# First two pairs of each feed-forward block as classical products on un-normalised input

### What does this kernel compute?

```python
def rmsnorm(x, g):
    y = x * lax.rsqrt(jnp.mean(x * x, axis=-1, keepdims=True) + EPS)
    return y * g
def modulate(x, g, shift, scale):
    return rmsnorm(x, g) * (1 + scale[..., None, :]) + shift[..., None, :]
def conv_ffn(h, w_up, conv_w, conv_b, w_down):
    u = dwconv_centered(h @ w_up, conv_w, conv_b)     # 3 taps along the tokens
    g, v = jnp.split(u, 2, axis=-1)
    return (jax.nn.silu(g) * v) @ w_down
# in each layer:
x = x + mod[5] * conv_ffn(modulate(x, norm_ffn_g[l], mod[3], mod[4]), *ffn)
```

### Which lines change?

For the first two pairs of each block (HEAD = 2) the gate and value tiles are computed as classical products: eight k-steps, three matmuls each, in two column halves, 96 matmuls a pair. Their input is x times the gain, not yet multiplied by the norm's reciprocal root. VectorE multiplies each tile by that row afterwards (`head_scale`), and the pads carry the shift, so that the convolution's bias absorbs it. The sums of squares and the norm's broadcast sit inside the first two head tiles. The fourth head tile waits for the last normalisation, which reads the same bank. Strassen products start with the third pair, and their first ten are ordered by FIRST. The token halves in the last tiles of both output projections and in both norms are gone. The second layer's un-normalised input lies in four tiles of its own.

```diff
+HEAD = 2
+FIRST = ((2, 2), (1, 2), (2, 3), (1, 3), (5, 2), (6, 2), (3, 2), (7, 2), (5, 3), (4, 2))
+HEAD_COL = (0, P, FF, FF + P)
...
         if p == 0:
-            jobs += [("P", x, i) for x, i in ((1, 0), (1, 1), (2, 0), (2, 1), (5, 0), (6, 0), (3, 0), (7, 0), (5, 1), (4, 0))]
+            jobs += [("H", t, half) for t in range(4) for half in range(2)]
+            jobs += [("P", x, i) for x, i in FIRST]
         else:
             jobs += [("P", 2, m0), ("P", 1, m0), ("P", 5, m0)]
-        for i in range(m0 + (p == 0), m0 + n - 1):
+        for i in range(m0 + (HEAD + 1 if p == 0 else 0), m0 + n - 1):
...
-            def ss_half(n, side):
-                pe.wait_ge(sq_added, ADD_AT[n, 7, side])
-                for c, at0 in enumerate(WINDOWS[side]):
-                    ins = mm(bank(6 + side, 1, c), sums(n)[:, at0:at0 + P], ones[:, 0:1], start=True, stop=True)
-                ins.then_inc(ss_done, 1)
             def rb(src, pair=4):
                 mm(bank(pair, P), ones[:, :], src[:, 0, :], start=True, stop=True)
             def norm_rb(n):
                 pe.wait_ge(diag_done, NORM_TURN[n])
-                rb(diag).then_inc(rb_done, 1)
-            def rb_half(n, side):
-                pe.wait_ge(diag_done, NORM_TURN[n, side])
-                rest = WINDOWS[side][1] + P - WINDOWS[side][2]
-                mm(bank(6 + side, 2 * P), ones[:, :], diag[:, 0:2, :], start=True, stop=True)
-                mm(bank(6 + side, P - rest, 2 * P), ones[:, :], diag[:, 2, rest:P], start=True, stop=True
-                   ).then_inc(rb_done, 1)
+                rb(diag, 6 if n in (1, 3) else 4).then_inc(rb_done, 1)
...
-            for m in range(1, 6):
+            for m in range(1, 8):
...
-            for m in range(6, 8):
-                begin(T_B + m, A_B + m)
-                cut_steps(m % 2, m % 2, g_of, LEFT).then_inc(half_mm, 1)
-            cut_steps(0, 0, g_of, RIGHT).then_inc(mm_done, 1)
-            pe.wait_ge(mod_done, 5)
-            ss_half(1, LEFT)
-            cut_steps(1, 1, g_of, RIGHT, inner=lambda: rb_half(1, LEFT)).then_inc(mm_done, 1)
...
+            def head(l, t):
+                n = 2 * l + 1
+                if t < 2:
+                    pe.wait_ge(acc_free_dve, dve_accs(A_O) + 6 + t if l else dve_accs(A_B + 6 + t))
+                elif t == 2 and l == 0:
+                    pe.wait_ge(mod_done, 6)
+                elif t == 3:
+                    pe.wait_ge(hx_done, 4 * l + 4)
+                for k in range(KD):
+                    if k % 4 == 0:
+                        pe.wait_ge(lo_pool, lo_pool_done(l, ("H", t, k // 4)))
+                    if t == 0:
+                        pe.wait_ge(xg_ready, KD * l + k + 1)
+                        if k in (0, 7):
+                            pe.wait_ge(shift_lo, (2, 3 + k // 7)[l])
+                    x_hi, x_lo = h_at_k(n, k)
+                    for i, (w, x) in enumerate(((w_hi, x_hi), (w_hi, x_lo), (w_lo, x_hi))):
+                        for cols in HALVES:
+                            ins = mm(acc(t)[:, cols], w[t % 2][:, k, :], x[:, cols], start=k == 0 and i == 0,
+                                     stop=k == KD - 1 and i == 2, skip_group_check=True)
+                    if k % 4 == 3:
+                        ins.then_inc(job_mm, 1)
+                    if (t, k) == (0, 5):
+                        ss(n)
+                    if (t, k) == (1, 2):
+                        norm_rb(n)
+                    if (l, t, k) == (0, 1, 5):
+                        ada_turn(5, 5).then_inc(ada_cols, 1)
+                if (l, t) == (0, 0):
+                    ada_steps(range(20, 24), own=4)
...
             def ffn(l):
-                if l == 0:
-                    pe.wait_ge(acc_free_dve, dve_accs(A_B + 6))
-                    ada_steps(range(20, 22), own=1)
-                ss_half(2 * l + 1, RIGHT)
-                if l == 0:
-                    ada_steps(range(22, 24), own=1)
-                    rb_half(1, RIGHT)
                 for job in JOBS:
+                    if job[0] == "H":
+                        if job[2] == 0:
+                            head(l, job[1])
+                        continue
                     if job[0] == "P":
                         product(l, *job[1:])
...
+            def high(n, k):
+                act.wait_ge(gain_done, n + 1)
+                hi, _ = h_at_k(n, k)
+                for s_, cols in SEGS:
+                    ins = A_(hi[:, cols], xT[:, k, cols], ACT.Copy, scale=gain1[:, n, k, s_:s_ + 1])
+                ins.then_inc(xg_hi, 1)
...
-            for m in range(6):
+            for m in range(8):
                 if m % 4 == 0:
                     act.wait_ge((x_back, x_back_hi)[m // 4], 16)
+                if m == 7:
+                    job_high(0, 0)
+                    job_high(0, 1)
+                if m:
+                    high(1, m - 1)
+                if m == 7:
+                    shift_high(1, 5)
                 square(1, m, (acc_free_dve, dve_accs(A_B + m)))
-            copy_t(0, 0)
-            square(1, 6, (x_left, 1), LEFT)
-            square(1, 7, (x_left, 2), LEFT)
+            high(1, 7)
...
+                job_high(l, 4)
+                root(n)
+                job_high(l, 5)
+                if l == 0:
+                    act.wait_ge(ada_mm, ada_done(23))
+                else:
+                    act.wait_ge(mm_done, T_END)
+                head_id(l, 0)
+                shift(0)
+                shift(1)
+                job_high(l, 6)
+                high_of("b11", slice(0, 2), h32[:, 0:2, 0:HW], 2)
+                silu(l, 0)
+                shift(2)
+                shift(3)
+                job_high(l, 7)
+                high_of("b11", slice(2, 4), h32[:, 2:4, 0:HW], 4)
+                head_id(l, 1)
+                shift(4)
+                shift(5)
                 high_of("b21", slice(0, 2), h32[:, 4:6, 0:HW], 6)
-                shift(range(6, 8), LEFT)
+                job_high(l, at)
+                shift(6)
+                shift(7)
                 high_of("b21", slice(2, 4), h32[:, 6:8, 0:HW], 8)
-                shift(range(0, 4), RIGHT)
-                job_high(l, 4)
-                shift(range(4, 8), RIGHT)
+                job_high(l, at + 1)
+                copy_t(l, HEAD)
+                head_id(l, 2)
...
+            def low(n, k):
+                dve.wait_ge(xg_hi, KD * (n // 2) + k + 1)
+                hi, lo = h_at_k(n, k)
+                for s_, cols in RANGES:
+                    ins = stt(lo[:, cols], xT[:, k, cols], gain1[:, n, k, s_:s_ + 1], f32(hi[:, cols]), ALU.mult,
+                              ALU.subtract)
+                    (step(ins) if s_ == 0 else ins.then_inc(xg_ready, 1))
...
-            mod_evac(4)
-            add_square(1, 5)
-            chain_1(0, 0)
-            for m in range(6, 8):
-                dve.wait_ge(half_mm, m - 5)
-                residual_cut(m, m % 2, LEFT, x_left)
-            add_square(1, 6, LEFT)
-            add_square(1, 7, LEFT)
-            dve.wait_ge(mm_done, T_B + 7)
-            residual_cut(6, 0, RIGHT, acc_free_dve)
-            inv_root(1, LEFT)
-            inverse(1, LEFT)
-            add_square(1, 6, RIGHT)
...
+            def head_scale(l, t):
+                value, i = divmod(t, 2)
+                m = PARAM_AT["ffn_conv_b"] + l * 44 + FT * value + i
+                dve.wait_ge(job_mm, job_done(l, ("H", t, 1)))
+                step(tt(acc(t), acc(t), rrow[:, :], ALU.mult))
+                step.wait()
+                step(cp(acc_wide(t)[:, 0:W + 2:W + 1], acc(t)[:, PADS]))
+                ts(small[:, 32 + 2 * t:34 + 2 * t], acc(t)[:, PADS], small[:, 28 + t:29 + t], par[:, m:m + 1], ALU.mult,
+                   ALU.add).then_inc(head_v, 1)
+            def head_taps(l, t):
+                value, i = divmod(t, 2)
+                buf, free, done = (cv, value_free, id_value) if value else (cg, gate_free, id_gate)
+                r = PARAM_AT["ffn_conv_w"] + l * 132 + FT * value + i
+                dve.wait_ge(done, FT * l + i + 1)
+                src = acc_wide(t)
+                step(stt(buf[:, :], src[:, 0:W], par[:, r:r + 1], buf[:, :], ALU.mult, ALU.add))
+                step.wait()
+                stt(buf[:, :], src[:, 2:W + 2], par[:, r + 88:r + 89], buf[:, :], ALU.mult, ALU.add).then_inc(free, 1)
+            def normalise(l, k):
+                for s_, cols in RANGES:
+                    n_ = cols.stop - cols.start
+                    ins = tt(h32[:, k:k + 2, cols], xT[:, k:k + 2, cols], bc(bank(6 + s_, n_), 1, 2), ALU.mult)
+                    (step(ins) if s_ == 0 else ins.then_inc(hx_done, 1))
...
-            def prepare(l, last):
+            def prepare(l):
                 n = 2 * l + 1
                 lo4, hi4 = slice(0, 4), slice(4, 8)
                 left, right = slice(0, HW), slice(HW, WS)
+                wc = PARAM_AT["ffn_conv_w"] + l * 132
+                step.wait()
```

(210 more changed lines are left out.)

282 lines of the change are left out of this document (140 added, 142 removed).

### What did one profiled run look like?

One profiled execution on the slowest core, in us unless ns is written; L12 is line 12 of the kernel. 1 busy time (PEld: TensorE's weight loads), 2 busy tenths in 40 slices (PEclk: granted clock), 3 DMA queues, 4 the chain that ended last, 5 costly groups with the idle time before them and its releaser, 6 DMA issues. The chain is left out here.

```text
span 1889.5 us, 32503 instructions
## 1 busy us (share of the span) xinstructions
PE 1782.0 (94%) x12593; PEld 1663.8 (88%) x12593; DVE 1043.9 (55%) x1752; ACT 890.4 (47%) x1653; POOL 1018.5 (54%) x739
## 2 busy tenths in 40 slices
PE   7999999799999999989999999989977999999997
PEld 5888798699999999979889899868977999999997
DVE  4556745664266346464666666587236742761563
ACT  4244414554255335433665755564026652662552
POOL 2534464667366536546555555544846773674572
PEclk9999999899999999999999999999988999999999
DMA  9631164243344334443433333233211332322222
GB/s 362 215 108 39 36 216 147 89 135 118 97 144 137 120 101 132 144 133 92 133 103 112 116 97 123 78 110 100 82 51 37 87 96 61 89 80 84 62 85 78
DMA packets 263857, 209.37 MB, mean 111 GB/s; under 512 B 9848, under 2 KB 238237, under 8 KB 263069
## 3 DMA queue, kind: packets, MB, share of 16 engines
q1 hardware_dynamic: 262989, 204.70, 35.0%
q10 hardware_dynamic: 720, 2.62, 0.4%
HBM read 196.63 MB, written 10.67 MB: 110 GB/s over the span
## 5 line engine op out<-in xcount | busy, mean ns | idle before, releaser
L1668 PE MATMUL ps<-comb,w_hi 128*128 128x322 f32 x2464 | 572.2, 317 | 33.5 <-DVE comb L2934 16.1
L1205 POOL TENSOR_SCALAR w_hi<-raw 128x512 fp32r<-128x512 f32 x158 | 242.9, 1554 | 434.6 <-PE ps L1316 266.1
L1223 POOL TENSOR_TENSOR w_lo<-raw,w_hi 128x512 fp32r<-128x512 f32 (+1 forms) x228 | 286.9, 1261 | 346.3 <-ACT w_hi L2109 346.0
L1668 PEld LDWEIGHTS ps<-comb,w_hi 128*128 128x128 f32 x2464 | 424.1, 192 | 48.2 <-issue 35.4
L1668 PE MATMUL ps<-comb,w_lo 128*128 128x322 f32 x1232 | 387.8, 315 | 0.0
L2109 ACT ACTIVATE w_hi<-raw 128x512 fp32r<-128x512 f32 (+1 forms) x228 | 138.4, 611 | 228.1 <-PE ps L1697 183.9
L1668 PEld LDWEIGHTS ps<-comb,w_lo 128*128 128x128 f32 x1232 | 236.4, 192 | 0.0
L1209 POOL TENSOR_TENSOR w_lo<-raw,w_hi 128x512 fp32r<-128x512 f32 x158 | 207.8, 1336 | 0.0
L2790 DVE SCALAR_TENSOR_TENSOR xT<-ps,mod,xT 128x128 f32<-128x128 f32 x108 | 54.5, 546 | 233.7 <-PE ps L1697 199.6
L1316 PE MATMUL ps<-h_hi,w_hi 128*128 128x324 f32 (+1 forms) x640 | 162.9, 336 | 3.2 <-DVE h_lo L3078 3.2
L1697 PE MATMUL ps<-g_hi,w_lo 128*128 128x324 f32 x704 | 161.5, 310 | 0.0
(11 more groups left out here) (398 smaller groups left out, 3507.4 us busy)
## 6 DMA issues: line engine op xcount, KB each, us to landing
raw<-in_ffn_w_up SPq DMA_DIRECT2D x176, 256.0 KB, 3.6
ada<-in_ada_w SPq DMA_DIRECT2D x20, 1024.0 KB, 10.2
ada<-in_ada_w SPq DMA_DIRECT2D x40, 512.0 KB, 5.0
raw<-in_ffn_w_down SPq DMA_DIRECT2D x80, 256.0 KB, 3.3
raw<-in_ssd_w_in SPq DMA_DIRECT2D x40, 512.0 KB, 4.1
R<-scr_acs SPq DMA_DIRECT2D x22, 512.0 KB, 5.1
raw<-in_att_w_in SPq DMA_DIRECT2D x16, 512.0 KB, 6.6
ada_att<-in_ada_w SPq DMA_DIRECT2D x8, 1024.0 KB, 7.0
```

Of the source, the lines that this page charges most:

```text
L1205: nc.gpsimd.tensor_scalar(w_hi[slot][:, a_:b_, :], raw[j][:, a_:b_, :], 1.0, None, ALU.mult).then_inc(w_hi_done, 1)
L1223: nc.gpsimd.tensor_tensor(job_lo_home(j, nk), job_src(job), job_hi_home(j, nk).bitcast(F32), ALU.subtract).then_inc(lo_pool, 1)
L1668: ins = mm(out, w[:, k, :], c[:, k, :], start=x in (1, 2, 3, 5) and (k, n_) == (0, 0), stop=x in (2, 3, 4, 5) and (k, n_) == (3, 2), skip_ ...
```

### How long did it take before?

| quantity | value |
|---|---|
| median of 3 runs | 1891.15 us (1886.89 to 1891.27) |
| profiled execution, its own time | 1891.3 us |
| its span in the profile | 1889.5 us |
| TensorE matmuls busy | 1782.0 us (94%), 12593 matmuls |
| VectorE busy | 1043.9 us (55%) |
| ScalarE busy | 890.4 us (47%) |
| GpSimd busy | 1018.5 us (54%) |
| mean granted TensorE clock | 0.976 |

### What did the forecast say?

The prediction took TensorE as the bound everywhere outside the blocks' entries. Adding 7 us of arithmetic and 28 us of new loss, less 42 us of old loss, gave -7 us: 1884 us, range 1869 to 1897.

### Did it help?

New time over old: 1.0027, so close to no change.

The changed kernel took 1894.84 us, median of 7 runs (1892.66 to 1898.99), beside 1891.15 us of the kernel before, median of 7 runs (1886.89 to 1892.57). The ratio is 1.0027, 95% interval 1.0014 to 1.0040 (the quotient of the medians, 1.0020, lies inside it): slower, by 3.7 us in the medians and by 2.7 us between the two profiled spans. A gain of 7 us had been forecast.

A forecast was written before the change was run, and what follows sets the result against it.

The forecast's parts named there:

- the new loss: At both feed-forward blocks' entries: TensorE time still lost after the change, put at 14 us a block, 28 us in all.
- 42 us of TensorE time: At both blocks' entries in the kernel before: about 42 us lost to waits and a granted clock of 0.80 to 0.83.
- 7 us of arithmetic: Four head pairs at 96 classical matmuls instead of 84 by Strassen: 48 more, 7.0 us, called certain.
- VectorE's list up to the fourth Strassen product: From the norm's broadcast on, VectorE's work in one order: about 29 us, against 23.5 us of TensorE matmuls.
- with waits on ScalarE: At each block's entry: named with the bank wait and reduced clock towards 14 us of loss, no size of its own.
- The bank wait: Fourth head tile waits for the norm's bank: counted within the 14 us of loss a block, no size of its own.
- The rival of 1898 us: In-order chain through three engines stalls the head's end about 21 us a block, plus 7 us arithmetic; slower by over 0.3%: 0.20.

### Why was the prediction wrong?

**The step that failed** is the one that sized the new loss. The prediction took 42 us of TensorE time as lost at the two blocks' entries, expected 28 us of loss to remain (14 a block) and 7 us of arithmetic to be added, and so forecast 7 us faster. Measured: 3.7 us slower in the medians, ratio 1.0027 (1.0014 to 1.0040). In the profiles the two entries together, each from a matmul ahead of the block to its first down-projection, take 444.0 us for 439.2. With 7.0 us of arithmetic added, the loss fell by only 2 to 3 us, not by 14, and about 40 us of it remain where 28 had been put.

**The main cause** is the order of ScalarE's and GpSimd's lists. The two hidden products of the new head (gate by value, made by GpSimd and copied by ScalarE) stand in those lists in front of work that Strassen's first products need. In block 2 ScalarE idles 14.0 us in two pieces (6.3 and 7.6 us) for GpSimd's product, while an instruction behind it that VectorE waits for is ready; VectorE waits for ScalarE, and TensorE for VectorE, 7.6 and 7.8 us at a time, with a granted clock of 0.55 in the ten us from 1450 us, in which the first of these stalls ends:

```profile
1450.00:1460.00 10.00, 6.45 (x27) 6.48 (x28) 9.70 (x11) 6.38 (x9) 5.92 (x3) 0.55 0.27 79
```

Moving one ScalarE instruction, the high part of pair 1's hidden tile, behind the copy of a Strassen product took the ratio from 1.0027 to 0.9985 (0.9972 to 0.9997). Moving pair 0's hidden product ahead of two low parts on GpSimd as well took it to 0.9945 (0.9928 to 0.9963). The change gains 8 to 10 us with those two places mended and loses 4 to 5 without. In the profiles the two entries take 434.3 us with the one move and 429.9 us with both: with both about 26 us of loss remain, close to the 28 that had been put. So the filling of TensorE was right as a mechanism, and what was missing from the sum were these hand-overs.

**Wrong engine, and too short a path.** The prediction summed VectorE's list up to the fourth Strassen product, 29 us, against 23.5 us of TensorE work. Most durations were right (taps 0.9 us each, normalisations 1.54 us for 1.43, scaling 0.83 us and small copies, 1.3 us in all), but the two low parts of b11, the three combinations and the low part of t1 took 11.0 us for 7.5, some of them with GpSimd at work beside them. That list is still not where the time is to be had: with VectorE's scaling and taps of the head cut to 8 of 642 columns, 8 us a block less, the kernel stayed at 1.0030 (1.0016 to 1.0044). In the trace VectorE idles 4.2 us for ScalarE at 1428.5 us and 10.7 us at 1470.5 us, and ScalarE is busy 9.97 of the 10 us from 1420 us on: shift, head's Identity, one table load of 1.28 us for Silu and the high parts.

```profile
1420.00:1430.00 10.00, 6.46 (x44) 6.20 (x43) 5.78 (x10) 9.97 (x18) 2.56 (x2) 1.00 0.13 38
```

```profile
1428.51 0.89 DVE L2999 SCALAR_TENSOR_TENSOR cg<-ps,par,cg 128x642 f32<-128x642 f32 x1 [4.16 <-ACT cg L2228]
```

Nothing in the sum stood for ScalarE or GpSimd but the words "with waits on ScalarE". And the sum ended too early. In block 2 the fourth Strassen product starts 38.6 us after VectorE begins to copy the norm's row, 15 us more than the 23.5 us of TensorE work, about the 14 that were put. The waits of 8.8 and 7.8 us in front of the eighth product, one in each block, come behind that and had no term; in the kernel before, no wait for that sum is longer than 0.7 us. They are the ones that moving ScalarE's instruction removed.

**The arithmetic is there, but it was not what cost.** The prediction called the 7.0 us of 48 matmuls certain. In the later half of the head matmuls lie in the shadow of the chain: with 64 of them (9.4 us) taken out of the third and fourth head tile the ratio was 1.0042 (1.0030 to 1.0055), no gain at all. What the matmuls of the first two head tiles cost was not tried.

**The bank wait** of the fourth head tile was foreseen and is there, 5.1 and 5.4 us. Taking it away alone gains nothing that shows: with the normalisations reading the norm's row from SBUF it went, the ratio stayed at 1.0035 (1.0021 to 1.0048), and TensorE waited 4.7 and 5.5 us for the low part of the Strassen operand b21 instead.

**A gain that was not counted.** The stretches that the sum took its 42 us from begin at 330 and 1405 us. Ahead of them the kernel before also stalls, in the token halves of the last output tiles, and the changed kernel does not: 311 matmuls against 257 from 290 to 330 us, and 198 against 138 from 1380 to 1410 us, where before TensorE waits 6.5 us for a low part of the weights from GpSimd. A miss in the favourable direction, about 17 us over both blocks by this count, and the chain took nearly all of it.

**The other side was named with the right size.** The rival of 1898 us (stalls of about 21 us a block, as before, and the arithmetic on top) is close to 1894.8 us, and the sum should have leaned to it: the old entry was already a chain through the other engines (in its profile the largest wait was for an operand's low part, 16.1 us), and filling TensorE beside it does not by itself shorten that chain. Its reason is not quite what the runs showed: the stalls are not the old ones kept, but new ones at other products, and two moves in the lists removed or shortened the largest of them.

Not tried: what a second buffer for cv would gain, as the one there is holds up the fourth tile's Identity until GpSimd has used it. The 1.5 us lost in block 1's later pairs go with waits for the side vectors' weights (0.7 us before, 3.1 us after) in the traces alone; no run isolates them.

### What carries over to other kernels?

Where TensorE waits through a chain of engines that each work through a list in order, independent work for it can just move the wait, and what the new part adds to those same lists can make the chain longer. Follow a wait to its end: here the row names VectorE, VectorE's row names ScalarE, ScalarE's names GpSimd, and the two moves that gained were in the last two lists, not in VectorE's. Before summing the busy list of one engine, look for instructions in any list that wait for another engine while ready ones stand behind them; moving one such instruction was worth 8 us here, where 16 us of VectorE work and 9 us of TensorE work, taken out over both blocks, gained nothing that shows.

### What did the runs show of the hardware?

VectorE and GpSimd hold each other up on operands in SBUF. A VectorE subtraction of two operands of 1288 elements takes 1.49 us with GpSimd idle but for its last 0.3 us, and 3.02 us when it starts 1 us into one of GpSimd's, in the changed kernel's timelines of block 2:

```profile
1434.27 1.49 DVE L3019 TENSOR_TENSOR t_t<-h 128x1288 f32<-128x1288 f32 x1
...
1453.92 3.02 DVE L3013 TENSOR_TENSOR comb<-t_t,comb 128x1288 fp32r<-128x1288 f32 x1
...
1452.88 2.70 POOL L1253 TENSOR_TENSOR comb<-h,comb 128x1288 fp32r<-128x1288 f32 x1 [5.37 <-ACT comb L2246]
```

With VectorE's scaling and taps cut to 8 columns the same two meet the other way round. VectorE starts first and keeps its 1.49 us, and GpSimd's takes 3.77 us:

```profile
1451.17 1.49 DVE L3013 TENSOR_TENSOR comb<-t_t,comb 128x1288 fp32r<-128x1288 f32 x1
...
1451.45 3.77 POOL L1253 TENSOR_TENSOR comb<-h,comb 128x1288 fp32r<-128x1288 f32 x1 [5.37 <-ACT comb L2246]
```

The Trainium skill has this in "SBUF — State Buffer", section "SBUF: two separate sides": the two share a pair of ports as an exclusive lock, and of a VectorE operation with two inputs in SBUF and a GpSimd one that reads SBUF, the one that starts first holds it for its whole length. The trace agrees: each time the later one takes about its own time and what was left of the other's (1.49 and 1.66 us against 3.02 us measured, 2.70 and 1.21 us against 3.77 us).
